# Expert gathers laid as 32 tokens x 4 slots, summed on TensorE alone

## The chip, the cores and the metric

One core of one Trainium2 chip runs the whole program. The metric is the device time in microseconds of one execution; the kernel before took 3313.6 us as the median of three runs (3311.37 to 3314.89). A change of 0.2% is about 6.6 us here.

## The reference, cut to what matters

The program is one decoder layer over 1024 tokens of 1024 features, all in float32. A mixer (sliding-window attention, retention, gates, projections) gives `x1`, and then each token retrieves 128 experts (8 heads x 16), each a row of a "down" and a row of an "up" table:

```
down = jnp.take(expert_down, eb, axis=0)
up = jnp.take(expert_up, eb, axis=0)
act = jax.nn.gelu(jnp.einsum("phkd,pd->phk", down, xb), approximate=False)
return jnp.einsum("phk,phkd->pd", gb * act, up)
...
x = layer_norm(DEEPNORM_ALPHA * x + y, ln_ffn_gain[l], ln_ffn_bias[l])
```

Per token and expert slot: a dot product of `x1` with the down row, a gelu, a factor from the softmax of the scores, and a multiple of the up row that is added up over the 128 slots. The tables are read by index: 1024 tokens x 128 slots x 8 KB is 1.07 GB.

## The kernel before, in words

The tokens are taken in 4 blocks of 256, each of 2 tiles of 128 tokens. The experts of a block are worked on as 128 groups `g`, 64 for each tile; a group is two gathers (PAIR = 2). One gather fetches, for one slot, the rows of all 128 tokens of a tile: partition p is token p, and a row has 2048 numbers, the down row and the up row. The gathers land in a ring of 10 buffers, five places of two (`PLACE` says which place a group uses).

- **POOL** (`gathers`, L333 to L347) issues the gathers in the order of the groups. Ahead of each group it waits until the place's last user is done: `used_before` (L274) names the semaphore, `up_done` of TensorE or `total_step` of VectorE.
- **VectorE** (`dots`, L1024) waits for the landing and takes the dot products with `x1` (L1034), two per group. `body` (L1062) then weaves in, group by group, the additions of `add` (L1038), a part of the "tail" where `g` is in `TAIL_AT`, and parts of the mixer of the next block, spread over groups 9 to 120 by `spread`. VectorE works strictly in the order of this program.
- **ScalarE** (`weigh`, L440) makes the gelu (L446), multiplies by the gate (L449), and writes for each gather a diagonal 128x128 matrix of the factors (L459).
- **TensorE** (`up`, L662) multiplies the diagonal with the up half of the buffer, two matmuls of 512 columns per gather, and adds up in PSUM (L673). It also does the matmuls of the next block's mixer, between the groups.
- 22 of the 128 groups of a block, `ON_VECTOR` (L49: every fourth from 13 to 61 and from 73 to 105), go round TensorE: VectorE adds them into `total` with two scalar_tensor_tensor (L1048), `VECTOR_LAG` = 2 groups after their dot products. `finish` (L989) adds `total` and the PSUM sum, normalizes, and the tile is stored.
- **SP** streams the mixer's weights (35 loads of 1 MB per block, L314).

The "tail" is the choice of experts for tile 1 of the block that is running: 14 parts (8 "rank", 4 "pick", "softmax", "gates"), from group 5 on every fourth group. The same choice for tile 0 is made by the mixer of the block before ("halves", "pick", L898, L915), which ends by copying `x1` (`publish`, L982). `kept_scores` (L177) hands scores from the mixer to the tail. Before block 0 the mixer runs alone and nothing can be gathered. Block 3 has no mixer beside it.

Of the kernel before, what the change touches and what calls it, by code (L numbers as in the profile page):

```python
# [48 lines left out]
ON_VECTOR = [*range(13, TGROUPS, 4), *range(TGROUPS + 9, GROUPS - 22, 4)]  # L49
ON_TENSOR = [g for g in range(GROUPS) if g not in ON_VECTOR]  # L50
VECTOR_LAG = 2
TOTAL_STEPS = TILES + PAIR * len(ON_VECTOR)
# [21 lines left out]
TAIL_AT = [HEAD + 4 * n for n in range(len(TAIL))]  # L74
# [27 lines left out]
C_IDENT, C_DIST, C_RMASK, C_QDEC, C_KDEC, C_IOTA, C_END = np.cumsum([0, P, 2 * P, RH * P, RH * P, RH, TOPK]).tolist()  # L102
# [7 lines left out]
def constants():  # L110
# [12 lines left out]
    c[:, C_IOTA:C_END] = np.arange(TOPK)[None, :]  # L123
# [3 lines left out]
def build(nc, xT_d, xn_d, w_d, keys_d, const_d, par_d, rows_d, out_d):  # L127
    slopes = [float(2.0 ** (-8.0 * (h + 1) / AH)) for h in range(AH)]
    chunk_decay = [float(np.exp(np.float32(P) * g)) for g in log_gammas()]
    with ExitStack() as ctx:  # L130
# [15 lines left out]
        iota = const[:, C_IOTA:C_END]  # L146
# [30 lines left out]
        kept_scores = sb("kept_scores", [P, PH, 2, NK])  # L177
# [17 lines left out]
        gsum = sb("gsum", [P, 2, PH])  # L195
        expert = sb("expert", [P, TILES, SLOTS], U32)
        gate = sb("gate", [P, TILES, SLOTS])
        x1 = sb("x1", [P, TILES, D])
        total = sb("total", [P, D])
# [24 lines left out]
        total_step = sem("total_step")  # L224
# [40 lines left out]
        def on_tensor(b, g):  # L265

            return at(b, len(ON_TENSOR), sum(n <= g for n in ON_TENSOR))

        def on_vector(b, g):

            begun = sum(any(n // TGROUPS == t and n <= g for n in ON_VECTOR) for t in range(TILES))
            return at(b, TOTAL_STEPS, begun + PAIR * sum(n <= g for n in ON_VECTOR))
# [59 lines left out]
        def _(pool):  # L332
            def gathers(b):  # L333
                for g in range(GROUPS):
# [3 lines left out]
                    if used_before(b, g) is not None:  # L338
                        let_go, value = used_before(b, g)
                        pool.wait_ge(let_go, value)  # L340
                        settle(pool)
# [12 lines left out]
        def _(act):  # L354
# [5 lines left out]
            def mixer(b, parts=PARTS):  # L360
                for part in parts:
# [62 lines left out]
                    elif kind == "halves":  # L424
# [6 lines left out]
                        act.activation(kept_scores[:, h].rearrange("p a n -> p (a n)"), bank[:, 2 * NK:], ACT.Copy).then_inc(scores_kept, 1)  # L431
# [8 lines left out]
            def weigh(b, g):  # L440
# [3 lines left out]
                if g - DEPTH in ON_VECTOR:  # L444
                    act.wait_ge(total_step, on_vector(b, g - DEPTH))
# [6 lines left out]
                if g in ON_VECTOR:  # L452
                    return
                n = ON_TENSOR.index(g)
# [41 lines left out]
        def _(pe):  # L496
# [165 lines left out]
            def up(b, g):  # L662

                if g in ON_VECTOR:
                    return
# [3 lines left out]
                pe.wait_ge(diag_ready, on_tensor(b, g))  # L669
                for i in range(PAIR):  # L670
                    buf = buffer(g, i)
                    for n in range(2):
                        last = pe.matmul(acc[:, t, n * 512:n * 512 + 512], diag[:, ON_TENSOR.index(g) % 2, i, :],  # L673
                                         rows[:, buf, 1, n * 512:n * 512 + 512],
                                         start=s0 + i == 0, stop=s0 + i == SLOTS - 1, skip_group_check=True)
# [25 lines left out]
        def _(dve):  # L701
            def mixer(b, parts=PARTS):
# [35 lines left out]
                for part in parts:  # L738
# [170 lines left out]
                    elif kind == "rank":  # L909
                        h = pos[0]  # L910
                        for half in range(2):
                            top16(val[:, half, h, :], idx[:, half, h, :], kept_scores[:, h, half, :],
                                  rest[:, half, :])
                        combine(h)
                    elif kind == "pick":  # L915
# [19 lines left out]
                        ins = dve.scalar_tensor_tensor(out=expert[:, t, slots], in0=part_e[:, 0, :], scalar=float(NK),  # L935
                                                       in1=part_e[:, 1, :], op0=ALU.mult, op1=ALU.add)
                        if q == 3:
                            ins.then_inc(experts_published, 1)
# [8 lines left out]
                    elif kind == "gates":  # L947
# [9 lines left out]
                        dve.tensor_tensor(gate[:, t, :].rearrange("p (h k) -> p h k", h=PH), topv[:, :, :],  # L957
                                               gsum[:, 1, :].unsqueeze(2).to_broadcast([P, PH, TOPK]), ALU.mult).then_inc(step, 1)
                        dve.wait_ge(step, count())
# [21 lines left out]

            def publish(b, t):  # L982
# [6 lines left out]
            def finish(b, t):  # L989
# [9 lines left out]
                dve.wait_ge(up_done, on_tensor(b, TGROUPS * (t + 1) - 1))  # L999
                dve.wait_ge(total_step, on_vector(b, TGROUPS * (t + 1) - 1))  # L1000
                dve.tensor_tensor(out, total[:, :], acc[:, t, :], ALU.add).then_inc(acc_read, 1)
# [20 lines left out]
            MIX_STEPS, TAIL_STEPS, FIN_STEPS = 188, 112, 16  # L1022

            def dots(b, g):  # L1024

                t = g // TGROUPS
                if g % TGROUPS == 0:
                    dve.wait_ge(published, at(b, TILES, t + 1))
                if g >= DEPTH or started(b):
                    dve.wait_ge(gelu_done, at(b, GROUPS, g - DEPTH + 1))  # L1030
                for i in range(PAIR):
                    buf = buffer(g, i)
                    dve.wait_ge(gathered[buf], arrived(b, g))
                    ins = dve.tensor_tensor_reduce(rows[:, buf, 0, :], rows[:, buf, 0, :], x1[:, t, :], 1.0, 0.0,  # L1034
# [3 lines left out]
            def add(b, g):  # L1038

                if g not in ON_VECTOR:  # L1040
                    return
# [112 lines left out]
```

## Time and profile before

| what | us |
|---|---|
| median of three runs without a profile | 3313.6 |
| the profiled execution, own time | 3308.2 |
| its span, first to last instruction | 3306.4 |
| first gather issued | 342.6 |
| last gather issued | 3272.2 |
| VectorE / TensorE busy in the span | 2263.4 / 2766.6 |

The profile shows one execution. The share of the DMA engines is the mean over 16 of them; a share of 1.01 is what the view shows when they are never idle. The row of a line gives busy time, mean duration of one instruction in ns, and the idle time of its engine just before it with what ended it. fp32 matmuls and weight loads stand as two records each.

### The profile page before, as it was taken

How to read it: one execution, taken by the hardware profiler on the slowest of the kernel's cores; microseconds unless marked ns; L12 is line 12 of the kernel's file. 1: busy time of each engine (PE TensorE's matmuls, PEld its weight loads, DVE VectorE, ACT ScalarE, POOL GpSimd, SP SyncE). 2: the span in 40 equal slices, each digit the busy share in tenths (PEclk: the TensorE clock that was granted, in tenths of full speed). 3: DMA queues.
4: the chain of work that ended last, by engine and by line, in shares of the span. 5: the costliest groups of instructions: out<-in, count | busy, mean ns of one | idle time of the engine just before them, and what ended most of it. 6: DMA issues, size and time to landing. Idle time of an engine off the chain costs nothing.

```text
span 3306.4 us, 34871 instructions
## 1 busy us (share of the span) xinstructions
PE 2766.6 (84%) x9920; PEld 1689.0 (51%) x9920; DVE 2263.4 (68%) x5001; ACT 828.0 (25%) x2776; POOL 1134.6 (34%) x1028
## 2 busy tenths in 40 slices
PE   8988688999889788999888888989988975666666
PEld 7877445666555444665655344656654422222222
DVE  2226688855778688865588678775678778866654
ACT  2001143222222234222222224222222322222222
POOL 0000343334333343343333433333333444444442
PEclk9999889999999989999999998999999987788889
DMA  4342899999999999999999999989999999999997
GB/s 167 115 153 98 364 395 390 380 409 426 415 401 395 426 394 374 396 403 423 426 382 406 414 405 361 418 367 423 426 393 403 389 425 415 404 406 420 423 425 332
DMA packets 170559, 1238.81 MB, mean 375 GB/s; under 512 B 18928, under 2 KB 19056, under 8 KB 20208
## 3 DMA queue, kind: packets, MB, share of 16 engines
q0 software_dynamic: 147456, 1073.81, 78.5%
q1 hardware_dynamic: 21744, 158.42, 12.0%
q10 hardware_dynamic: 1152, 4.19, 0.3%
q8 instruction: 84, 1.38, 0.2%
q14 instruction: 123, 1.01, 0.1%
HBM read 1232.16 MB, written 4.19 MB: 374 GB/s over the span
## 4 chain that ended last, share of the span: by engine, by line
PE 36%; DMA 28%; DVE 18%; issue 12%; POOL 3%; ACT 3%; DVEq 0%; POOLq 0%; ACTq 0%; SPq 0%
DMA rows<-rows_dram,expert 28%; PE ps L673 18%; PE ps L530 9%; DVE rows L1034 4%; PE ps L525 3%; POOL rows L344 3%; PE ps L635 2%; DVE total L1048 2%; PE ps L622 1%; DVE rest L718 1%; ACT diag L459 1%; DVE onehot L930 1%; DVE onehot L925 1%; DVE part_e L932 1%; ACT hact L449 1%
## 5 line engine op out<-in xcount | busy, mean ns | idle before, releaser
L673 PE MATMUL ps<-rows,diag 128*128 128x512 f32 x3392 | 1645.0, 637 | 435.7 <-ACT diag L459 435.2
L344 POOL DMA_INDIRECT rows<-rows_dram,expert x1024 | 1134.4, 1108 | 2138.3 <-PE ps L673 818.0
L1034 DVE CUSTOM_DVE_ANT_0 rows<-rows,x 128x1024 f32<-128x1024 f32 x1024 | 1229.3, 1224 | 668.8 <-DMA rows<-rows_dram,expert 632.6
L673 PEld LDWEIGHTS ps<-rows,diag 128*128 128x128 f32 x3392 | 672.4, 204 | 1303.9 <-issue 747.5
L530 PE MATMUL ps<-xT,weights 128*128 128x256 f32 x2880 | 643.3, 382 | 18.0 <-DMA weights<-weights_dram 8.2
L530 PEld LDWEIGHTS ps<-xT,weights 128*128 128x128 f32 x2880 | 550.2, 192 | 124.5 <-issue 44.5
L446 ACT ACTIVATE hact<-hdot 128x2 f32<-128x2 f32 x512 | 103.7, 203 | 1786.8 <-DVE hdot L1034 1786.4
L459 ACT ACTIVATE diag<-const,hact 128x128 f32<-128x128 f32 x848 | 294.2, 394 | 114.9 <-PE ps L673 80.1
L449 ACT ACTIVATE hact<-hact,gate 128x1 f32<-128x1 f32 x1024 | 245.6, 286 | 16.8
L1048 DVE SCALAR_TENSOR_TENSOR total<-rows,hact,total 128x1024 f32<-128x1024 f32 x176 | 225.9, 1284 | 3.6
L525 PEld LDWEIGHTS ps<-weights,xT 128*128 128x128 f32 x1152 | 131.4, 192 | 6.8 <-issue 6.6
L525 PE MATMUL ps<-weights,xT 128*128 128x128 f32 x1152 | 131.8, 275 | 0.0
L635 PE MATMUL ps<-weights,merged 128*128 128x128 f32 x1024 | 120.1, 280 | 10.3 <-DVE merged L861 10.3
L635 PEld LDWEIGHTS ps<-weights,merged 128*128 128x128 f32 x1024 | 119.3, 196 | 17.5 <-DVE merged L861 11.4
L1034 DVE DVE_READ_ACCUMULATOR2_ANT hdot<- 128x1 f32 x1024 | 84.0, 82 | 0.0
L858 DVE SCALAR_TENSOR_TENSOR pick8k<-pick8k,ps 128x512 f32<-128x512 f32 x32 | 21.9, 683 | 63.4 <-PE ps L622 63.4
L622 PE MATMUL ps<-attnT,weights 128*128 128x256 f32 x256 | 60.5, 379 | 0.9 <-ACT pick8k L415 0.9
L622 PE MATMUL ps<-pick8k,weights 128*128 128x256 f32 x256 | 60.5, 379 | 0.0
L379 ACT ACTIVATE pick8k<-pick8k,small 128x256 f32<-128x256 f32 (+1 forms) x64 | 30.9, 483 | 115.2 <-DVE small L773 115.2
L622 PEld LDWEIGHTS ps<-attnT,weights 128*128 128x128 f32 x256 | 48.6, 190 | 17.9 <-issue 12.6
L405 ACT ACTIVATE pick8k<-ps 128x512 f32<-128x512 f32 x40 | 23.4, 586 | 133.2 <-PE ps L530 95.4
L645 PE MATMUL ps<-const,x1n 128*128 128x128 f32 x64 | 13.1, 372 | 46.6 <-DVE x1n L897 46.6
(133 smaller groups left out, 1357.8 us busy)
## 6 DMA issues: line engine op xcount, KB each, us to landing
weights<-weights_dram SPq DMA_DIRECT2D x140, 1024.0 KB, 8.9
rows<-rows_dram,expert POOLq DMA_INDIRECT x1024, 11.4
xT<-xT_dram SPq DMA_DIRECT2D x4, 1024.0 KB, 4.9
x1n<-xn_dram SPq DMA_DIRECT2D x4, 1024.0 KB, 13.2
out_dram<-x ACTq DMA_DIRECT2D x8, 512.0 KB, 9.0
par<-par_dram SPq DMA_DIRECT2D x1, 2308.0 KB, 15.1
const<-const_dram SPq DMA_DIRECT2D x1, 714.0 KB, 8.2
keys<-keys_dram SPq DMA_DIRECT2D x1, 128.0 KB, 14.9
```

Of the source, the lines that this page charges most:

```text
L344: pool.indirect_dma_start(out=rows[:, buf].rearrange("p a d -> p (a d)"), out_offset=None, in_=rows_d, in_offset=bass.IndirectOffsetOnAxis ...
L446: act.activation(hact[:, g % DEPTH, :], hdot[:, g % DEPTH, :], ACT.Gelu).then_inc(gelu_done, 1)
L449: ins = act.activation(hact[:, g % DEPTH, i:i + 1], hact[:, g % DEPTH, i:i + 1], ACT.Copy, scale=gate[:, t, s0 + i:s0 + i + 1])
L459: ins = act.activation(diag[:, n % 2, i, :], ident, ACT.Copy, scale=hact[:, g % DEPTH, i:i + 1])
L525: last = pe.matmul(o, xT[:, k, t * P:t * P + P], w[:, u, k, :], start=k == 0, stop=k == KD - 1)
L530: last = pe.matmul(bank[:, u * NT:u * NT + NT], w[:, u, k, :], xT[:, k, :], start=k == 0, stop=k == KD - 1)
L622: last = pe.matmul(bank[:, side * NT:side * NT + NT], w[:, m % 2, side * 4 + k, :], src[:, k, :], start=k == 0, stop=k == 3)
L635: last = pe.matmul(o, merged[:, k, t * P:t * P + P], w[:, u, k, :], start=k == 0, stop=k == KD - 1)
L673: last = pe.matmul(acc[:, t, n * 512:n * 512 + 512], diag[:, ON_TENSOR.index(g) % 2, i, :], rows[:, buf, 1, n * 512:n * 512 + 512], start= ...
L718: dve.match_replace(scratch, vals[:, 0:8], src, LOWEST).then_inc(step, 1)
L1034: ins = dve.tensor_tensor_reduce(rows[:, buf, 0, :], rows[:, buf, 0, :], x1[:, t, :], 1.0, 0.0, ALU.mult, ALU.add, hdot[:, g % DEPTH, i:i ...
L1048: dve.scalar_tensor_tensor(out=total[:, :], in0=rows[:, buffer(g, i), 1, :], scalar=hact[:, g % DEPTH, i:i + 1], in1=total[:, :], op0=ALU. ...
```

## The change

A gather now fetches 4 slots for 32 tokens: partition 32s + i holds token 32c + i and slot 4q + s, where c is 0 to 3 and counts the gathers of such a four. The sums over the four slots then fall into the matmul: the stationary is 128x32 (four 32x32 diagonals on top of each other, `fold` scaled by the factors), and its product goes to the 32 partitions of quadrant c of the PSUM sum. The two gathers of a group go to two neighbouring quadrants, that is to two column tiles of TensorE, and the loop order takes the two by turns.

All 128 groups go this way: `ON_VECTOR`, `VECTOR_LAG`, `total` and `add` are gone, and POOL waits for `up_done` alone. VectorE gets new work: `deal` puts the indices and the gates of a tile into the new order (16 small copies each, so 32 per tile), and `lay` writes each quadrant of `x1` four times into `laid` (16 copies of 32 partitions x 1024 per tile): ahead of block 0 at once, later in two halves after groups 62, 63, 126 and 127 (`turn_over`). `dots` reads `laid` in place of `x1` and waits for `x1_laid`. The tail is woven in every third group instead of every fourth. `kept_scores` takes the space of `vr` and `swish`. `finish` multiplies `x1` by ALPHA itself.

```diff
-ON_VECTOR = [*range(13, TGROUPS, 4), *range(TGROUPS + 9, GROUPS - 22, 4)]
-VECTOR_LAG = 2
+Q = 32
+NQ = P // Q
...
-TAIL_AT = [HEAD + 4 * n for n in range(len(TAIL))]
+TAIL_AT = [HEAD + 3 * n for n in range(len(TAIL))]
...
+    c[:, C_FOLD:C_END] = np.tile(np.eye(Q), (NQ, 1))
...
-        diag = sb("diag", [P, 2, PAIR, P])
+        diag = sb("diag", [P, 2, PAIR, Q])
...
-            return (total_step, on_vector(b, n)) if n in ON_VECTOR else (up_done, on_tensor(b, n))
+            return at(b, GROUPS, n + 1)
...
-                if g - DEPTH in ON_VECTOR:
-                    act.wait_ge(total_step, on_vector(b, g - DEPTH))
...
-                if n > 1 or started(b):
-                    act.wait_ge(up_done, at(b, len(ON_TENSOR), n - 1))
+                if g > 1 or started(b):
+                    act.wait_ge(up_done, at(b, GROUPS, g - 1))
                 for i in range(PAIR):
-                    ins = act.activation(diag[:, n % 2, i, :], ident, ACT.Copy, scale=hact[:, g % DEPTH, i:i + 1])
+                    ins = act.activation(diag[:, g % 2, i, :], fold, ACT.Copy, scale=hact[:, g % DEPTH, i:i + 1])
...
-                for i in range(PAIR):
-                    buf = buffer(g, i)
-                    for n in range(2):
-                        last = pe.matmul(acc[:, t, n * 512:n * 512 + 512], diag[:, ON_TENSOR.index(g) % 2, i, :],
+                for n in range(2):
+                    for i in range(PAIR):
+                        last = pe.matmul(acc[quadrant((s0 + i) % NQ), t, n * 512:n * 512 + 512], diag[:, g % 2, i, :],
...
+            def deal(to, table):
+                for c in range(NQ):
+                    for s in range(NQ):
+                        ins = dve.tensor_copy(to[quadrant(s)].rearrange("p (q c) -> p q c", c=NQ)[:, :, c],
+                                              table[quadrant(c)].rearrange("p (q s) -> p q s", s=NQ)[:, :, s])
+                return ins
+            def lay(t, first):
+                for c in (first, first + 1):
+                    for s in range(NQ):
+                        ins = dve.tensor_copy(laid[quadrant(s), c, :], x1[quadrant(c), t, :])
+                ins.then_inc(x1_laid, 1)
...
-                dve.tensor_tensor(out, total[:, :], acc[:, t, :], ALU.add).then_inc(acc_read, 1)
+                dve.scalar_tensor_tensor(out=out, in0=out, scalar=ALPHA, in1=acc[:, t, :],
+                                         op0=ALU.mult, op1=ALU.add).then_inc(acc_read, 1)
...
-            def add(b, g):
...
-                    dve.scalar_tensor_tensor(out=total[:, :], in0=rows[:, buffer(g, i), 1, :],
...
+            def turn_over(b, g, more=True):
+                if g % TGROUPS < TGROUPS - 2 or (g >= TGROUPS and not more):
                     return
+                if g % TGROUPS == TGROUPS - 2:
+                    dve.wait_ge(published, at(b, TILES, g // TGROUPS + 2))
+                dve.wait_ge(dots_done, at(b, GROUPS, g + 1))
+                lay((g // TGROUPS + 1) % TILES, g % 2 * PAIR)
...
+            dve.wait_ge(published, 1)
+            lay(0, 0)
+            lay(0, PAIR)
             head(0)
```

## Rows read from the trace of the kernel before

**Rows 1.** The page: busy us of each engine, share of the span, instructions.

```profile
PE 2766.6 (84%) x9920; PEld 1689.0 (51%) x9920; DVE 2263.4 (68%) x5001; ACT 828.0 (25%) x2776; POOL 1134.6 (34%) x1028
```

**Rows 2.** Stretches: us, busy PE, PEld, DVE, ACT, POOL, clock, DMA share, GB/s.

```profile
343.00:3280.00 2937.00, 2463.32 (x8264) 1430.09 (x8264) 2125.93 (x4558) 787.41 (x2676) 1133.99 (x1024) 0.93 0.98 405
1102.00:1870.00 768.00, 679.40 (x2481) 418.18 (x2481) 564.44 (x1250) 209.88 (x698) 285.11 (x257) 0.95 0.98 403
3200.00:3270.00 70.00, 53.12 (x116) 20.50 (x114) 35.73 (x58) 19.37 (x71) 28.71 (x30) 1.00 1.01 427
```

**Rows 3.** Waits of POOL: total us, times, longest.

```profile
POOL rows L344 <- PE ps L673: 818.0, 257, 17.3
POOL rows L344 <- DVE total L1048: 755.9, 85, 17.5
```

**Rows 4.** Stretches again: three of the deepest dips of the DMA share.

```profile
633.00:642.00 9.00, 9.00 (x42) 7.17 (x41) 8.96 (x13) 2.15 (x9) 2.13 (x2) 1.00 0.16 46
1399.00:1406.00 7.00, 7.00 (x33) 5.60 (x32) 6.96 (x10) 1.38 (x5) 1.14 (x1) 1.00 0.33 102
2435.00:2440.00 5.00, 4.52 (x17) 2.26 (x17) 4.93 (x8) 2.34 (x7) 2.50 (x2) 1.00 0.38 115
```

**Rows 5.** Timeline round the second dip: start, us, engine, line, what.

```profile
1379.18 1.23 DVE L1034 CUSTOM_DVE_ANT_0 rows<-rows,x 128x1024 f32<-128x1024 f32 x1 [0.43 <-DMA rows<-rows_dram,expert]
1386.08 3.60 PE L673 MATMUL ps<-rows,diag 128*128 128x512 f32 x8
1401.45 2.60 DVE L1048 SCALAR_TENSOR_TENSOR total<-rows,hact,total 128x1024 f32<-128x1024 f32 x2
1404.85 1.14 POOL L344 DMA_INDIRECT rows<-rows_dram,expert  x1 [12.19 <-DVE total L1048]
```

**Rows 6.** Timeline: what ended the POOL waits of the other two dips.

```profile
639.57 1.14 POOL L344 DMA_INDIRECT rows<-rows_dram,expert  x1 [13.45 <-DVE total L1048]
2436.66 1.56 POOL L344 DMA_INDIRECT rows<-rows_dram,expert  x1 [12.71 <-PE ps L673]
```

**Rows 7.** Groups by line: VectorE's additions and copies, ScalarE's diagonals and factors.

```profile
L1048 DVE SCALAR_TENSOR_TENSOR total<-rows,hact,total 128x1024 f32<-128x1024 f32 x176 | 225.9, 1284 | 3.6
L987 DVE COPY x<-x1n 128x1024 f32<-128x1024 f32 x8 | 6.5, 815 | 1.0 <-DVE topp L724 0.7
L942 DVE COPY gsum<-topv 128x8 f32<-128x8 f32 x8 | 1.4, 176 | 0.0
L459 ACT ACTIVATE diag<-const,hact 128x128 f32<-128x128 f32 x848 | 294.2, 394 | 114.9 <-PE ps L673 80.1 <-ACT hact L449 1.2
L449 ACT ACTIVATE hact<-hact,gate 128x1 f32<-128x1 f32 x1024 | 245.6, 286 | 16.8
```

**Rows 8.** Groups by line: TensorE's sums, and the one product with 64 stationary columns.

```profile
L673 PE MATMUL ps<-rows,diag 128*128 128x512 f32 x3392 | 1645.0, 637 | 435.7 <-ACT diag L459 435.2
L564 PE MATMUL ps<-pick8k,v 128*64 128x512 f32 x64 | 30.9, 605 | 0.0
```

**Rows 9.** Timeline: that product in the prologue, and a weight load of L673.

```profile
51.99 1.93 PE L564 MATMUL ps<-pick8k,v 128*64 128x512 f32 x4
53.86 1.09 PE L554 MATMUL ps<-const,pick8k 128*128 128x128 f32 x8
1501.52 0.19 PEld L673 LDWEIGHTS ps<-rows,diag 128*128 128x128 f32 x1 [0.24 <-issue]
```

**Rows 10.** Timeline of VectorE: a rank part of the tail, first and last instruction.

```profile
1210.93 0.28 DVE L714 MAX8 val<-kept_scores 128x8 f32<-128x128 f32 x1
...
1217.57 0.42 DVE L724 FIND_INDEX8 topp<-topv,rest 128x8 uint32<-128x256 f32 x1
```

**Rows 11.** Timeline: first gather, first dot product, first gather after a release.

```profile
342.58 1.07 POOL L344 DMA_INDIRECT rows<-rows_dram,expert  x1 [342.12 <-DVE expert L935]
348.50 1.23 DVE L1034 CUSTOM_DVE_ANT_0 rows<-rows,x 128x1024 f32<-128x1024 f32 x1 [3.82 <-DMA rows<-rows_dram,expert]
361.17 0.94 POOL L344 DMA_INDIRECT rows<-rows_dram,expert  x1 [4.81 <-PE ps L673]
```

More of the change, by code:

```diff
@@ L175, in build @@
         swish = merged[:, GROUP:, :].rearrange("p a b -> p (a b)").rearrange("p (t n) -> p t n", t=TILES)
-        kept_scores = sb("kept_scores", [P, PH, 2, NK])
+        kept_scores = [half.rearrange("p (h a n) -> p h a n", h=PH // 2, a=2) for half in (
+            vr[:, :, :].rearrange("p t n -> p (t n)"), swish.rearrange("p t n -> p (t n)"))]
         onehot = sb("onehot", [P, 2 * QUARTER, TOPK])
@@ L263, in arrived, with quadrant @@
             return at(b, 16 * PLACE.count(PLACE[g]), 16 * PLACE[:g + 1].count(PLACE[g]))
[L265 to L272, printed above, removed]
+        def quadrant(n):
+            return slice(n * Q, (n + 1) * Q)
         def used_before(b, g):
@@ L430, in mixer @@
                             act.wait_ge(experts_published, at(b, TILES, 0))
[L431 removed]
+                        act.activation(kept_scores[h // 4][:, h % 4].rearrange("p a n -> p (a n)"), bank[:, 2 * NK:], ACT.Copy).then_inc(scores_kept, 1)
                     elif kind == "query":
@@ L911, in mixer @@
                         for half in range(2):
-                            top16(val[:, half, h, :], idx[:, half, h, :], kept_scores[:, h, half, :],
+                            top16(val[:, half, h, :], idx[:, half, h, :], kept_scores[h // 4][:, h % 4, half, :],
                                   rest[:, half, :])
@@ L933, in mixer @@
                         dve.wait_ge(step, count())
-                        ins = dve.scalar_tensor_tensor(out=expert[:, t, slots], in0=part_e[:, 0, :], scalar=float(NK),
+                        ins = dve.scalar_tensor_tensor(out=ranked[:, slots], in0=part_e[:, 0, :], scalar=float(NK),
                                                        in1=part_e[:, 1, :], op0=ALU.mult, op1=ALU.add)
                         if q == 3:
-                            ins.then_inc(experts_published, 1)
+                            ins.then_inc(step, 1)
+                            dve.wait_ge(step, count())
+                            deal(expert[:, t, :], ranked[:, :]).then_inc(experts_published, 1)
                     elif kind == "softmax":
@@ L1019, in finish @@
                 yield
-            MIX_STEPS, TAIL_STEPS, FIN_STEPS = 188, 112, 16
+            MIX_STEPS, TAIL_STEPS, FIN_STEPS = 190, 114, 16
             def dots(b, g):
-                t = g // TGROUPS
-                if g % TGROUPS == 0:
-                    dve.wait_ge(published, at(b, TILES, t + 1))
+                t, first = g // TGROUPS, g % 2 * PAIR
+                if g % TGROUPS < 2:
+                    dve.wait_ge(x1_laid, at(b, 2 * TILES, 2 * t + g % 2 + 1))
                 if g >= DEPTH or started(b):
@@ L1033, in dots @@
                     dve.wait_ge(gathered[buf], arrived(b, g))
-                    ins = dve.tensor_tensor_reduce(rows[:, buf, 0, :], rows[:, buf, 0, :], x1[:, t, :], 1.0, 0.0,
+                    ins = dve.tensor_tensor_reduce(rows[:, buf, 0, :], rows[:, buf, 0, :], laid[:, first + i, :], 1.0, 0.0,
                                                    ALU.mult, ALU.add, hdot[:, g % DEPTH, i:i + 1])
                 ins.then_inc(dots_done, 1)
-            def add(b, g):
-                if g not in ON_VECTOR:
+            def turn_over(b, g, more=True):
+                if g % TGROUPS < TGROUPS - 2 or (g >= TGROUPS and not more):
                     return
-                t, first = g // TGROUPS, on_vector(b, g) - PAIR
-                if g == min(n for n in ON_VECTOR if n // TGROUPS == t):
-                    dve.tensor_scalar(total[:, :], x1[:, t, :], ALPHA, None, ALU.mult).then_inc(total_step, 1)
-                dve.wait_ge(gated, at(b, GROUPS, g + 1))
-                for i in range(PAIR):
-                    dve.wait_ge(total_step, first + i)
-                    dve.scalar_tensor_tensor(out=total[:, :], in0=rows[:, buffer(g, i), 1, :],
-                                             scalar=hact[:, g % DEPTH, i:i + 1], in1=total[:, :],
-                                             op0=ALU.mult, op1=ALU.add).then_inc(total_step, 1)
+                if g % TGROUPS == TGROUPS - 2:
+                    dve.wait_ge(published, at(b, TILES, g // TGROUPS + 2))
+                dve.wait_ge(dots_done, at(b, GROUPS, g + 1))
+                lay((g // TGROUPS + 1) % TILES, g % 2 * PAIR)
             def head(b):
@@ L1067, in body @@
                     dots(b, g)
-                    add(b, g - VECTOR_LAG)
+                    turn_over(b, g, mix is not None)
                     if g in TAIL_AT:
```

38 lines of the change are left out of this document (16 added, 22 removed).

## The prediction

> **What bounds the kernel now.** I read the stretches first, engine by engine: from the first gather (343 us) to the landing of the last (3280 us) the DMA engines work at a mean share of 0.98 and 405 GB/s, where a stretch without a gap shows 1.01 and 427 GB/s [rows 2]. No engine is as full: over the span VectorE is busy for 68% and TensorE for 84% [rows 1]. So the gathers bound these 2937 us, and their bytes do not change. What a change can win is the time in which DMA is idle: (1.01 - 0.98)/1.01 x 2937 = 87 us, give or take 15 for the rounding; (1 - 405/427) x 2937 = 151 us is the most, were the weights beside the gathers to stream as well as gathers alone.
>
> Next I asked where that idle time lies and who causes it. It lies in some forty dips of a few microseconds, such as 9 us at a share of 0.16 [rows 4]. Each ends when POOL issues a gather that it had held back because the place in the ring was not free: 85 waits on VectorE's additions, 8.9 us each, and 257 on TensorE's sums, 3.2 us each [rows 3]. Of the eight deepest dips six end with the first kind [rows 5, 6], so I put two thirds of the idle time, 58 us, down to the additions and 29 us to TensorE. The second dip shows the mechanism. Group 45's last dot product starts at 1379.2, and TensorE has summed the group before it by 1389.7; but group 45 is VectorE's, and VectorE adds it only after two more groups, a rank part and a stretch of the mixer, at 1401.5 to 1404.05. POOL, which goes in order, held the next gather for 12.2 us, and DMA ran dry [rows 4, 5].
>
> **The change part by part.** *Additions removed.* 176 x 1.284 = 226 us of VectorE go, and 8 scalings of a tile at a copy's 0.8, some 6 us [rows 7]. That is not the gain, as VectorE is not the bound; the gain is that every place is now freed by TensorE, a few us after the dots, whatever VectorE does next. Group 45 above would be summed at about 1392, and the dip at 1399 would not open. VectorE's delays still reach the ring through late dots, so I take 50 of the 58 us; bounds 25 and 58.
>
> *TensorE.* Its sums go from 848 to 1024 gathers, as 128x32 stationaries. A group now takes 8 records, 3.60 us less the tail of the last, 0.43 apart: 3.44 us [rows 5, 9]. A product with 64 stationary columns takes 605 ns where 128 take 637, so narrower is not faster by itself [rows 8]. Upper end: 3.44 us per group. Lower end: two column tiles wholly side by side, 1.72. No row shows two tiles at once. I take 2.15: the two records of one matmul follow each other on their tile, and in order only the second of one tile runs beside the first of the next, so 8 records fill 5 slots of 0.43. I lean to the low side because the two outputs share neither stationary columns nor PSUM partitions. The mixer's own work is 2766.6 - 1645.0 = 1122 us for four blocks [rows 1, 8], 280 each. In a block of 768 us TensorE had 106 x 3.44 + 280 = 645 us at full clock, 679 at the granted 0.95 (a mean of stretches at its two levels, 1.2 and 2.4 GHz), which is what is shown busy [rows 2]. After: 128 x 2.15 + 280 = 555, so the other kind of dip shrinks too: 29 us to about 20, a gain of 9 (bounds 0 and 25).
>
> Here two rules of the Trainium skill speak against the change. Switching between a 128x64 product and full ones costs nothing much in the trace: four records from 51.99 leave room for the next at 53.71, and it starts at 53.86, at most 0.15 us later [rows 9]. The Trainium skill ("TensorEngine Tiling (Array Packing)", Tiling Modes) says that a change of tiling mode drains TensorE. And the loads of stationaries of L673 sit inside a stream spaced 0.43 us, so they cost nothing [rows 5, 9]. The Trainium skill ("TensorE: Matmul & The Clock Gate", Part 3) says that a load runs beside matmuls only on other row groups, and column tiles share all rows; by that rule each of the 8 loads would come on top of the sum, at most 8 x 0.19 = 1.5 us per group as an estimate of mine, still under the pace of DMA.
>
> *ScalarE.* 848 diagonals of 394 ns become 1024 of between 286 (128x1) and 394 [rows 7]: at some 0.31, 317 us against 334. Nothing, hidden under the waits for dots: ScalarE is busy for 25% [rows 1]. It now waits for the sum of group g - 2 in every group; behind that wait stand its gelus and the mixer's copies, and a quicker TensorE ends it sooner.
>
> *`lay`.* 16 copies per tile, 128 in all. A copy of 128x1024 takes 0.82 us [rows 7]; with 32 partitions the ends are the 0.18 of a tiny copy and the 1.28 of an addition; I take 0.8, since nothing shows that fewer partitions are quicker. That is 6.4 us after each of two neighbouring groups, at the seven changes of tile. Behind it on VectorE stand the next dots, and behind those everything that frees the ring. A rank part is a burst of the same size, 7.1 us [rows 10], and one of these is absorbed while two close together make a dip; a group lasts 768/128 = 6.0 us. Two groups here take 2 x (2 x 1.23 + 6.4) = 17.7 us against 12 [rows 2, 5]. I charge 2.5 us for each of the seven, 17 us (bounds 0 and 50).
>
> *`deal`.* 256 copies at about 0.18 [rows 7], 46 us of VectorE, 2.9 us at a time: hidden by the ring, save in the prologue. VectorE's balance is 2263 - 232 + 102 + 46 = 2179 us, less than before. *Denser tail*: the same work in groups 5 to 44; the additions that stood there (0.65 us per group) are gone and the rank parts rise from 7.1/4 to 7.1/3 per group at most, +0.6: even, 0 (bounds 0 and 15). *`kept_scores`* in other memory, `finish` with one operand swapped: nothing; order on VectorE covers both. No DMA is added or moved, and SP's queue is untouched; POOL has the same 1024 issues.
>
> *Prologue.* The first gather waits for one `deal`, +2.9 us. The first dots wait for `lay`: they were at 348.5; now the experts are there 3 us later, then come the gates, 2.9 of `deal` and 12.8 of `lay`, about 365. The ten free buffers carry DMA some 25 us, and the first release comes 12.7 us after the first dots [rows 11], some 6 us after the ring is empty but with a queue in flight. I charge 6 in all (bounds 3 and 16).
>
> **The sum**: -50 - 9 + 17 + 6 + 0 = -36 us on 3308.2, the profiled execution's own time, is 3272. The median of the runs is 5.4 us above that execution, so I say 3278.
>
> **The rivals.** *TensorE's tiles do not run side by side* (the change then does not do what its words say). TensorE would need 128 x 3.44 + 280 = 720 us per block, 758 at a clock of 0.95, against 768: it becomes the bound in the three blocks with a mixer, from about 3.4 us per group on. Before, it stood idle for 89 us of a block [rows 2]; if half of that stays, as it works in order behind the mixer's waits, a block takes 758 + 45 = 803, +35 x 3 = +105; with none, -10 x 3. The middle, with `lay` and the prologue, is about 3350, slower. For it: no row shows two tiles at once. Against it: disjoint columns and partitions. *`lay` and the tail eat the gain*: at 7 us for each change of tile (49), 16 in the prologue and 15 for the tail, the sum is -59 + 80, cut to about 0 where waits overlap: 3310. For it: deep dips come after long stretches of VectorE; against it: the bursts come when the tail is over. *More than the sum*: all 87 us come back and `lay` is hidden, 3308 - 87 + 6 + 5 = 3232; within the likeliest case, its lower end.
>
> **How the numbers follow.** A measurement can tell 0.2%, 6.6 us. The likeliest case has a chance of 0.72, with 3235 to 3308 as its own range; the rival of TensorE 0.18, that of the bursts 0.10. Faster: nearly all of the first, 0.70. Same: most of the third and a little of the others, 0.10. Slower: the second and a little of the third, 0.20. The range for 8 in 10 runs from the end of the first case to the middle of the second: 3232 to 3350.
>
> **What would show it.** Right: POOL has no waits on VectorE; records of L673's successor start in pairs; the DMA share from first to last gather is 0.99 or more; dips are left round groups 62 to 65 and 126 to 130. Wrong: records that start 0.43 apart one by one and a TensorE at 95% in the stretches with a mixer (the first rival), or dips of over 5 us at every change of tile (the second). A share of 0.99 with no gain in time would mean that DMA itself got slower with the new order of rows, which I hold for unlikely.

## The result, and the profile after

The changed kernel takes 3302.3 us (median of eleven runs, 3294.1 to 3305.0) beside 3310.7 of the kernel before on the same chip: a ratio of 0.997 (95% interval 0.9961 to 0.9979). It is shorter by 0.3%, where I forecast 1.1%. Its profiled execution took 3298.05 us, with a span of 3295.9.

The page's engine line of the changed kernel, to be read beside [rows 1]:

```profile
PE 2288.4 (69%) x10624; PEld 1242.1 (38%) x10624; DVE 2182.9 (66%) x5201; ACT 807.9 (25%) x2952; POOL 1160.3 (35%) x1028
```

The waits of POOL, as in [rows 3], are of one kind now besides the prologue's; no gather waits for VectorE's additions any more, but the waits on TensorE have grown from 818.0 to 1485.8 us:

```profile
POOL rows L344 <- PE ps L666: 1485.8, 328, 18.5
POOL rows L344 <- DVE expert L983: 346.1, 1, 346.1
```

Groups by line answer to [rows 7, 8]: the sums, the diagonals, the laying out of `x1`, and one half of the deal:

```profile
L666 PE MATMUL ps<-rows,diag 128*32 128x512 f32 x4096 | 1089.7, 750 | 808.2 <-ACT diag L454 807.7
...
L454 ACT ACTIVATE diag<-const,hact 128x32 f32<-128x32 f32 x1024 | 272.8, 313 | 57.4 <-PE ps L666 41.3
...
L991 DVE COPY laid<-x 32x1024 f32<-32x1024 f32 x128 | 87.6, 685 | 2.2
...
L983 DVE COPY expert<-ranked 32x32 uint32<-32x32 uint32 x128 | 26.7, 209 | 1.9
```

The timeline of TensorE shows two groups (start, length, line, count of records), with the weight loads of the first:

```profile
1498.64 4.05 PE L525 MATMUL ps<-xT,weights 128*128 128x256 f32 x18
1502.62 1.91 PE L666 MATMUL ps<-rows,diag 128*32 128x512 f32 x8
...
1510.18 3.63 PE L666 MATMUL ps<-rows,diag 128*32 128x512 f32 x8 [5.65 <-ACT diag L454]
...
1502.62 0.14 PEld L666 LDWEIGHTS ps<-rows,diag 128*32 128x32 f32 x4 [0.33 <-issue]
1503.08 0.12 PEld L666 LDWEIGHTS ps<-rows,diag 128*32 128x32 f32 x2 [0.31 <-issue]
1503.51 0.12 PEld L666 LDWEIGHTS ps<-rows,diag 128*32 128x32 f32 x2 [0.31 <-issue]
```

Eight records take 1.91 us, against 3.60 for eight full ones [rows 5]: two at a time, so four places of 0.43 us and the tail of the last. The second group, after 5.65 us without work, takes 3.63; the stretches below give its granted clock as 0.51, the level of 1.2 GHz, and that of the first as 1.00, 2.4 GHz.

Stretches of the changed kernel, columns as in [rows 2]: the two groups, the blocks with a mixer, the whole of the gathers, and the full rate.

```profile
1502.60:1504.50 1.90, 1.90 (x9) 0.38 (x8) 1.87 (x3) 0.00 (x0) 0.00 (x0) 1.00 1.05 435
1510.18:1513.80 3.62, 3.62 (x8) 0.55 (x8) 1.01 (x1) 0.43 (x1) 1.52 (x2) 0.51 1.01 414
...
1102.00:1870.00 768.00, 553.40 (x2664) 310.59 (x2660) 545.66 (x1302) 203.63 (x740) 287.79 (x258) 0.86 0.99 404
...
343.00:3274.00 2931.00, 1989.40 (x8976) 985.95 (x8976) 2047.42 (x4764) 769.02 (x2855) 1160.12 (x1024) 0.83 0.99 407
3200.00:3260.00 60.00, 35.19 (x96) 5.80 (x96) 29.64 (x48) 14.88 (x62) 29.17 (x25) 0.73 1.01 422
```

Here lies the puzzle. DMA's share rose to 0.99, as hoped, TensorE is far from full, and yet the gathers' phase is hardly shorter. The last row says why: where the DMA engines have no gap at all they now move 422 GB/s, where they moved 427 before [rows 2]. The page's GB/s row, 40 slices of the span, shows the same all along; first the kernel before, then the changed one:

```profile
GB/s 167 115 153 98 364 395 390 380 409 426 415 401 395 426 394 374 396 403 423 426 382 406 414 405 361 418 367 423 426 393 403 389 425 415 404 406 420 423 425 332
```

```profile
GB/s 167 115 153 89 343 377 380 421 421 421 404 416 408 409 378 353 419 421 421 421 398 421 401 415 354 404 421 421 418 400 421 374 422 421 417 421 408 422 421 320
```

Before, the ceiling was 426 and few slices reached it. After, fifteen of the 40 slices stand at 421 or 422: the ring seldom runs dry, but its ceiling is 1.3% lower, and 1.3% of 2915 us (first to last gather, 346.6 to 3261.1) is 38 us.

### The profile page after: what moved, and what is told of

It reads as the page before. It is cut to its first block, busy times and chain, and to the rows that moved or that the text cites. A ratio compares the mean times of both kernels' runs of the same rounds, so it can differ in the third digit from the quotient of the medians.

```text
span 3295.9 us, 36582 instructions
## 1 busy us (share of the span) xinstructions
PE 2288.4 (69%) x10624; PEld 1242.1 (38%) x10624; DVE 2182.9 (66%) x5201; ACT 807.9 (25%) x2952; POOL 1160.3 (35%) x1028
## 3 DMA queue, kind: packets, MB, share of 16 engines
q14 instruction: 123, 1.01, 0.1%
## 4 chain that ended last, share of the span: by engine, by line
DMA 39%; PE 24%; DVE 19%; issue 12%; ACT 4%; POOL 2%; DVEq 0%; POOLq 0%; ACTq 0%; SPq 0%
DMA rows<-rows_dram,expert 38%; PE ps L666 10%; PE ps L525 8%; DVE rows L1046 4%; POOL rows L344 2%; PE ps L520 2%; PE ps L630 2%; PE ps L617 1%; DVE rest L711 1%; DMA weights<-weights_dram 1%; DVE laid L991 1%; ACT diag L454 1%; DVE onehot L918 1%; DVE onehot L923 1%; DVE part_e L925 1%
## 5 line engine op out<-in xcount | busy, mean ns | idle before, releaser
L344 POOL DMA_INDIRECT rows<-rows_dram,expert x1024 | 1160.1, 1133 | 2101.5 <-PE ps L666 1485.8
L1046 DVE CUSTOM_DVE_ANT_0 rows<-rows,laid 128x1024 f32<-128x1024 f32 x1024 | 1226.6, 1224 | 726.6 <-DMA rows<-rows_dram,expert 697.5
L666 PE MATMUL ps<-rows,diag 128*32 128x512 f32 x4096 | 1089.7, 750 | 808.2 <-ACT diag L454 807.7
L666 PEld LDWEIGHTS ps<-rows,diag 128*32 128x32 f32 x4096 | 204.9, 125 | 1552.0 <-ACT diag L454 1119.1
L525 PE MATMUL ps<-xT,weights 128*128 128x256 f32 x2880 | 664.3, 390 | 29.6 <-DMA weights<-weights_dram 10.7
L454 ACT ACTIVATE diag<-const,hact 128x32 f32<-128x32 f32 x1024 | 272.8, 313 | 57.4 <-PE ps L666 41.3
L520 PEld LDWEIGHTS ps<-weights,xT 128*128 128x128 f32 x1152 | 132.2, 194 | 15.3 <-issue 15.1
L991 DVE COPY laid<-x 32x1024 f32<-32x1024 f32 x128 | 87.6, 685 | 2.2
L651 PE MATMUL ps<-keys,attnT 128*128 128x128 f32 x256 | 44.7, 328 | 57.3 <-ACT attnT L358 56.6
L651 PEld LDWEIGHTS ps<-keys,attnT 128*128 128x128 f32 x256 | 37.9, 227 | 83.5 <-ACT attnT L358 56.0
L754 DVE SCALAR_TENSOR_TENSOR pick8k<-const,ps 128x256 f32<-128x256 f32 (+1 forms) x64 | 22.5, 401 | 57.5 <-PE ps L538 55.3
```

The source lines that it names most:

```text
L344: pool.indirect_dma_start(out=rows[:, buf].rearrange("p a d -> p (a d)"), out_offset=None, in_=rows_d, in_offset=bass.IndirectOffsetOnAxis ...
L454: ins = act.activation(diag[:, g % 2, i, :], fold, ACT.Copy, scale=hact[:, g % DEPTH, i:i + 1])
L520: last = pe.matmul(o, xT[:, k, t * P:t * P + P], w[:, u, k, :], start=k == 0, stop=k == KD - 1)
L525: last = pe.matmul(bank[:, u * NT:u * NT + NT], w[:, u, k, :], xT[:, k, :], start=k == 0, stop=k == KD - 1)
L651: last = pe.matmul(bank[:, (t * 2 + half) * P:(t * 2 + half + 1) * P], queryT[:, half, t * P:t * P + P], keys[:, half, :], start=True, sto ...
L666: last = pe.matmul(acc[quadrant((s0 + i) % NQ), t, n * 512:n * 512 + 512], diag[:, g % 2, i, :], rows[:, buffer(g, i), 1, n * 512:n * 512 ...
```

## The experiments

Times are medians; ratios are to the kernel before on the same chip, with their 95% intervals.

### What lowered the ceiling

Four theories: the new order of rows (32 tokens x 4 slots, so that the rows of one gather come from four slots), the reads of TensorE from the ring, a deeper queue of gathers, or the place of the ring. The last comes from the allocation: buffers are laid one after another, and `const`, which lies ahead of the ring, has 32 more columns, the `fold`. In the compiled programs the ring begins at byte 58,112 of each partition before the change and at 58,240 after, 128 bytes further.

**The rows of a slot from four heads** (changed kernel):

```diff
-                                              table[quadrant(c)].rearrange("p (q s) -> p q s", s=NQ)[:, :, s])
+                                              table[quadrant(c)][:, s * Q:(s + 1) * Q])
```

> The changed kernel, but the four slots of a gather come from four different heads (slots q, q+32, q+64, q+96 in place of 4q to 4q+3); work and result stay the same. In the changed kernel the DMA engines, when never idle, move 421 GB/s where they moved 427 before. Theory of the rows: a token's neighbouring slots in one head share half of their index, so their rows lie in one megabyte or whole megabytes apart, are fetched at the same moment and get in each other's way. Then this run shows 427 GB/s in stretches without a gap, packets of 309 ns at the median, and about 3302 - 35 = 3267 us. Theories of the addresses in SBUF, of TensorE's reading and of the deeper queue: still 421 GB/s, 3302 us give or take 5.

Measured: 3299.9 us, 0.9965 (0.9951 to 0.9978). With another choice of the rows that share a gather the full rate is still 421.

```profile
3200.00:3260.00 60.00, 34.83 (x100) 5.65 (x101) 29.96 (x49) 14.57 (x60) 28.42 (x24) 0.74 1.01 421
```

**The order of TensorE's matmuls** (changed kernel):

```diff
-                for n in range(2):
-                    for i in range(PAIR):
+                for i in range(PAIR):
+                    for n in range(2):
```

> The changed kernel with the loops of up exchanged: both halves of one gather first, then those of the other, so that successive matmuls stay on one column tile. Theory of TensorE's reading: two tiles side by side read the ring twice as fast and delay DMA's writes; with one at a time the rate comes back to 427 GB/s, and the time falls to some 3270 us unless the slower sums cost it again. The others: 421 GB/s. For the sums: a group's 8 records, 1.91 us in the changed kernel where the two tiles alternate, take about 3.2 us; the time rises by 5 to 40 us if TensorE's speed matters to the ring, and stays within 5 us if it does not.

Measured: 3298.0 us, 0.9958 (0.9945 to 0.9972), a rate of 421 again, and 748 ns for a record of the sums against 750. The slower group that was expected, 3.2 us, did not come:

```profile
1511.45 1.92 PE L666 MATMUL ps<-rows,diag 128*32 128x512 f32 x8 [0.54 <-ACT diag L454]
```

The two tiles ran side by side in this order too, so TensorE read the ring as fast as before, and this run does not test the theory. The shift by 512 bytes below does.

**The kernel before, moved by 128 bytes** (nothing of the change):

```diff
-C_IDENT, ..., C_IOTA, C_END = np.cumsum([0, ..., RH, TOPK]).tolist()
+C_IDENT, ..., C_IOTA, C_PAD, C_END = np.cumsum([0, ..., RH, TOPK, 32]).tolist()
```

> The kernel before with 32 unused columns at the end of const, so that everything behind it, the ring first of all, lies 128 bytes further on, as in the changed kernel. Theory of the addresses: DMA's rate without a gap falls from 427 to 421 GB/s and the time rises by some 30 to 40 us to 3345. The others: 427 GB/s and 3311 us, no difference.

Measured: 3335.9 us, 1.0077 (1.0053 to 1.0102), slower by 25 us (30 to 40 were expected), with 32 columns that nothing reads. The full rate falls from 427 to 420:

```profile
343.00:3311.00 2968.00, 2459.09 (x8271) 1425.89 (x8272) 2129.20 (x4565) 789.48 (x2679) 1126.87 (x1024) 0.93 0.98 402
3200.00:3260.00 60.00, 42.59 (x89) 16.77 (x88) 31.86 (x50) 15.82 (x58) 27.80 (x28) 0.94 1.01 420
```

**The changed kernel, moved on to 512 bytes**:

```diff
-C_IDENT, ..., C_FOLD, C_END = np.cumsum([0, ..., TOPK, Q]).tolist()
+C_IDENT, ..., C_FOLD, C_PAD, C_END = np.cumsum([0, ..., TOPK, Q, 96]).tolist()
```

> The changed kernel with 96 more unused columns at the end of const, so that everything behind const lies 512 bytes (not 128) further than in the kernel before: the ring of gathered rows begins at byte 58,624 of each partition, against 58,112 before and 58,240 in the changed kernel; nothing else differs. Theory (the place of the buffers took back the gain of the change): the full rate of the gathers, seen in stretches in which the DMA engines are all busy, is 427 GB/s again instead of 421, and the time is 3302 - 24 = about 3278 us (3270 to 3284), a ratio of 0.988 to 0.991 to the kernel before. Rival (the change itself slows the gathers, and the 128 bytes only do so in the kernel before): the rate stays at 421 and the time at 3298 to 3304 us.

Measured: 3273.3 us, 0.9864 (0.9849 to 0.988). The rate is back, and with it the gain:

```profile
GB/s 169 116 155 78 334 385 371 426 427 427 423 398 420 419 391 348 425 426 427 425 392 427 405 415 353 400 426 427 424 392 426 386 424 427 423 427 412 427 427 323
```

```profile
343.00:3250.00 2907.00, 1986.85 (x8976) 988.91 (x8976) 2049.19 (x4766) 769.54 (x2857) 1157.03 (x1024) 0.84 0.99 410
3180.00:3240.00 60.00, 32.96 (x98) 5.62 (x96) 29.72 (x50) 14.67 (x61) 28.71 (x24) 0.79 1.01 428
```

The two changed kernels differ by 96 unused columns and by 0.997/0.9864 = 1.0107, 35 us; their own medians differ by 29 us, as they ran on two chips and the kernel before took 3319.0 us on the second. The kernel before suffered by 25 us. That it suffered less may be because it lets DMA run dry more often; no run shows that. The new order of rows, TensorE's reads and the queue of gathers are those of the change, at 428 GB/s: the other three theories fall here.

**Moved on to 256 bytes** (32 columns in place of the 96):

> The changed kernel with 32 more unused columns at the end of const: the ring begins at byte 58,368, that is 256 bytes further than before; 58,368 is a multiple of 512, and the place of the kernel before, 58,112, is 256 off such a multiple. Theory (a multiple of 256 bytes is enough): 427 GB/s and 3270 to 3284 us, as with a shift of 512. Rival 1 (the slow places are all but those 256 off a multiple of 512): 421 GB/s or less and 3298 us or more. Rival 2 (a multiple of 512 is better still): a rate above 428 and less than 3268 us.

Measured: 3275.5 us, 0.9863 (0.9848 to 0.9879), 427 GB/s. A multiple of 256 is enough.

**The ring moved, with all behind it, but not what lies ahead**, by an unused buffer between the weights and the ring:

```diff
+        spacer = sb("spacer", [P, 96])
         rows = sb("rows", [P, RING, 2, D])
```

> The changed kernel with an unused buffer of 384 bytes between the weights and the ring: the ring and all behind it lie 512 bytes further than before, const, par, keys and weights stay where the changed kernel has them, 128 bytes further than before (par, keys, weights). Theory (the ring's own place decides): 427 GB/s and the time of the shift by 512 within 5 us, 3270 to 3284. Rival (the weights' place, whose transfers run beside the gathers, decides): 421 GB/s and 3298 us or more.

Measured: 3275.3 us, 0.9866 (0.9851 to 0.9881), 427 GB/s. The place of the weights, whose transfers run beside the gathers, does not matter here. The buffers behind the ring moved in every one of these runs; that the ring itself decides, as the place where the gathers land, is argued from that and not tested apart.

**64 bytes past a multiple of 256** (48 columns):

> The changed kernel with 48 more unused columns at the end of const: the ring begins at byte 58,432, that is 64 past a multiple of 256, where the changed kernel's own place is 128 past one. Theory (only multiples of 256 bytes are fast): the full rate is 421 GB/s or lower, and 3295 to 3310 us. Rival (what is off by 128 is bad, what is off by 64 is not): 427 GB/s and 3270 to 3280 us.

Measured: 3300.1 us, 0.9969 (0.9954 to 0.9985), a full rate of 421 to 422. 64 bytes off are as dear as 128.

**The kernel before, moved by 256 bytes** (64 columns):

> The kernel before with 64 unused columns at the end of const: everything behind const lies 256 bytes further, the ring at 58,368, a multiple of 256 again (the shift by 128 cost 0.77%). Theory (the place against a multiple of 256 decides, not the shift nor the longer const): 427 GB/s and a ratio of 0.998 to 1.002. Rival (any shift or the longer const costs): 1.005 to 1.01.

Measured: 3314.0 us, 1.0005 (0.9994 to 1.0017), 428 GB/s. Neither moving nor a longer `const` costs anything by itself.

So the place against 256 bytes is what decides: a ring that begins at a multiple of 256 bytes takes gathers at 427 or 428 GB/s (three places, 58,112, 58,368 and 58,624), one that begins 64 or 128 bytes past it at 420 to 422 (the change itself and the four kernels with edits there). The Trainium skill ("DMA: Bandwidth & Descriptors", How a descriptor splits into AXI transactions) says that a transaction has to start at a multiple of 256 bytes, so that a descriptor with another start begins its first one below it and pays for bytes it does not use. The Trainium skill words this for bytes that are fetched; I carry it over to the side where a gather lands. By that count a row of 8192 bytes then costs (128 + 8192)/32 = 260 beats in place of 256, which I estimate at 1.6%, 420 GB/s; the runs at 128 bytes agree with 420 to 422. At 64 bytes the same count gives 258 beats, some 424, and there the run differs: it shows 421 to 422, no better than at 128.

### The parts of the sum

**No additions on VectorE, full stationaries** (the kernel before with an empty `ON_VECTOR`; `finish` scales `x1` as in the change):

```diff
-ON_VECTOR = [*range(13, TGROUPS, 4), *range(TGROUPS + 9, GROUPS - 22, 4)]
+ON_VECTOR = []
```

> The kernel before, gathers of 128 tokens and 128x128 diagonals as they were, but with no group on VectorE: all 128 groups of a block are summed on TensorE, and finish multiplies x1 itself. TensorE then needs 128 x 3.44 + 280 = 720 us per block of 768. Theory of the additions (my prediction): POOL's waits on VectorE and the dips after them go, but TensorE's queue takes their place: 3290 to 3330 us. Rival: TensorE becomes the bound, 3350 us or more. Theory of the deeper queue: more gathers under way at once slow DMA to 421 GB/s here too; theories of rows, addresses and column tiles: 427 GB/s.

Measured: 3325.8 us, 1.0045 (1.0029 to 1.006), slower, at a full rate of 427. In the blocks with a mixer TensorE is busy for 730 of 768 us:

```profile
1102.00:1870.00 768.00, 730.46 (x2650) 444.48 (x2649) 504.28 (x1190) 219.24 (x728) 277.30 (x254) 0.98 0.98 397
```

So taking the additions from VectorE pays only because the sums became cheap. My first rival is seen here at work: its 720 us per block at full clock are these 730. The cost is 15 us, inside the rival's own ends for three blocks, -30 and +105, and below their middle of +37.

**The laying out with a quarter of the copies** (at the place of the shift by 512):

```diff
-                    for s in range(NQ):
-                        ins = dve.tensor_copy(laid[quadrant(s), c, :], x1[quadrant(c), t, :])
+                    ins = dve.tensor_copy(laid[:, c, :], x1[:, t, :])
```

> The changed kernel with the ring 512 bytes further than before, and x1 laid out by one copy of 128 partitions for each c instead of four copies of 32 (leaves out that every quadrant gets the tokens of all four: the dot products are taken with other rows of x1). It issues 16 copies a pass of the block less by 12 for each tile, 32 copies x 685 ns against 128 x 685 ns: 66 us less work on VectorE. Theory (the copies stand beside the gathers, but a part of them makes VectorE late at the turn of the tile): 3 to 12 us less than the kernel with the same place and four copies. Rival (the prediction's term, 17 us for the laying out, was right): 13 to 20 us less. Rival (all hidden): within 3 us.

This kernel leaves out that every quadrant gets the tokens of all four, so its result is another one. Measured: 3263.3 us, 0.9833 (0.9819 to 0.9846). Against 0.9864 that is 0.3%, 10 us for 66 us of copies: within what the first theory expected, with intervals that just part. Most of the copies are hidden; the prediction's 17 us for all of them was of the right order.

**The ranking parts closer, in the kernel before**:

```diff
-TAIL_AT = [HEAD + 4 * n for n in range(len(TAIL))]
+TAIL_AT = [HEAD + 3 * n for n in range(len(TAIL))]
```

> The kernel before, with the ranking parts three groups apart instead of four, as in the change; nothing else of the change. Theory (the pace of the tail is worth nothing, the prediction's term of 0): within 0.15% of the kernel before. Rival (the closer parts bunch VectorE's work): 0.1 to 0.5% slower, up to the prediction's bound of 15 us.

Measured: 3329.7 us, 1.0056 (1.0038 to 1.0074): 18.5 us for one number, at a full rate of 427. My theory fell: the prediction had 0 for it, and 15 at most. One stretch, in the kernel before and then in this run, and the gather that POOL held there:

```profile
1270.00:1305.00 35.00, 30.11 (x92) 17.26 (x93) 26.52 (x63) 15.05 (x47) 11.83 (x11) 0.85 0.87 337
```

```profile
1270.00:1305.00 35.00, 22.93 (x59) 12.70 (x60) 29.96 (x73) 13.28 (x39) 8.45 (x7) 0.76 0.72 284
1293.60 1.14 POOL L344 DMA_INDIRECT rows<-rows_dram,expert  x1 [12.11 <-DVE total L1048]
```

In this run a rank part is followed at once by a whole softmax of the mixer's attention scores, and VectorE takes no dot product for 14 us, from 1273.8 to 1287.9; in this stretch of the kernel before, dot products lie between the two. The same happens once in each block with a mixer. Over the three stretches (from 505 us for 30 us, from 1270 and from 2040 for 35 us each) DMA's mean shares are 0.90, 0.87 and 0.85 before and 0.67, 0.72 and 0.71 here. Against a share of 1.01 that is 14 us lost before and 31 here: about 17 of the 18.5 us.

**In the changed kernel: three and a half groups apart** (at the place of the shift by 512):

```diff
-TAIL_AT = [HEAD + 3 * n for n in range(len(TAIL))]
+TAIL_AT = [HEAD + 7 * n // 2 for n in range(len(TAIL))]
```

> The changed kernel with the ring 512 bytes further than before and the ranking parts three and a half groups apart on average (5, 8, 12, 15, ...) instead of three; all else as in the change. Theory (the closer pace costs the changed kernel what it cost the kernel before, 0.56%, and half a step gives half of it back): 0.2 to 0.4% less than the kernel with the same place and pace 3, that is a ratio to the kernel before of 0.982 to 0.985 against 0.9864. Rival (without the additions VectorE has room, and the pace costs the changed kernel nothing): 0.985 to 0.988.

Measured: 3246.7 us, 0.9807 (0.9794 to 0.9821), the fastest kernel of this study: 0.9807/0.9864 = 0.9942, 19 us less than with a pace of three by the ratios (27 us by the medians, on two chips), and more than the theory expected. The mean rate over the gathers is 414, and the waits of POOL on TensorE, which were 1471.1 us with a pace of three at the same place, are shorter:

```profile
POOL rows L344 <- PE ps L666: 1435.2, 345, 19.3
```

```profile
343.00:3222.00 2879.00, 1990.50 (x8972) 987.27 (x8974) 2046.00 (x4764) 769.62 (x2855) 1168.16 (x1024) 0.84 0.99 414
3150.00:3210.00 60.00, 34.34 (x98) 5.67 (x96) 29.75 (x50) 15.49 (x64) 28.83 (x25) 0.74 1.01 427
```

The traces show the meeting of bursts here too. With a pace of three at the same place, a rank part runs into the first half of a softmax and no dot product is taken from 1207.1 to 1217.4; with three and a half there are dot products between them. The stretch with a pace of three, then with three and a half:

```profile
1200.00:1235.00 35.00, 20.04 (x77) 10.60 (x78) 29.56 (x75) 12.71 (x43) 5.63 (x6) 0.64 0.83 322
```

```profile
1205.00:1240.00 35.00, 24.62 (x98) 13.26 (x99) 30.58 (x79) 17.51 (x57) 13.12 (x12) 0.80 0.97 382
```

**Four groups apart, and the mixer begun later** (same place; the scores that the ranking reads lie in buffers that the mixer writes again, so it may not begin as early):

```diff
-TAIL_AT = [HEAD + 3 * n for n in range(len(TAIL))]
-MIX_START = 9
+TAIL_AT = [HEAD + 4 * n for n in range(len(TAIL))]
+MIX_START = 13
```

> The changed kernel with the ring 512 bytes further than before, the ranking parts four groups apart as in the kernel before, and the mixer's parts begun four groups later (group 13 instead of 9), since the scores of the ranking lie in buffers that the mixer writes again. Theory (the pace of three costs as much as in the kernel before): 0.4 to 0.6% less than with pace 3, a ratio of 0.980 to 0.983. Rival (the pace costs the changed kernel nothing, or the mixer's parts squeezed into 108 groups instead of 112 take it back): 0.985 to 0.989.

Measured: 3275.2 us, 0.989 (0.9875 to 0.9905), no better than a pace of three, as the rival expected; mean rate 409.

```profile
343.00:3255.00 2912.00, 1991.38 (x8972) 987.11 (x8974) 2045.04 (x4763) 770.40 (x2855) 1161.49 (x1024) 0.84 0.98 409
```

```profile
1250.61 1.02 POOL L344 DMA_INDIRECT rows<-rows_dram,expert  x1 [15.10 <-PE ps L666]
```

Here a rank part and a whole softmax meet again: no dot product from 1231.0 to 1245.0, a gather held for 15.1 us, and a DMA share of 0.10 from 1244 to 1252; the block after shows the same wait at 2009.86. So the pace matters, by some 19 us, but wider is not simply better: what counts in these traces is whether a rank part meets a long part of the mixer. How much of the 19 us that is, and whether the mixer in 108 groups took back some of it, stays open: no run had the pace of four with the mixer's start unmoved.

## Why the prediction was wrong, step by step

**What failed** is one sentence of the part on `deal`: "No DMA is added or moved". With "their bytes do not change" it made 427 GB/s a constant. No gather was added, but the landing place of each moved by 128 bytes, the full rate fell to 421 or 422, and that took 29 to 35 us of the gain. At a place with the old remainder the change gives 0.9864; on the 3313.6 us of the forecast that is 3268.5 (3264 to 3274), where I had 3278. The diff had the move in plain sight, a wider `C_END` ahead of the ring.

**What bounds the kernel: right.** DMA did, and does so even more.

**Additions: right in kind, size not shown.** The waits on VectorE are gone, all 85, but most of their time came back as waits on TensorE (1485.8 us against 818.0), which itself waits for ScalarE's diagonals and so for the dots. Without the additions and with full stationaries the time rose by 15 us, so the 50 us of this term and the 9 of the next cannot be had one by one.

**TensorE: right in kind, the gain a little low.** The tiles run wholly side by side, 1.91 us a group where I took 2.15: records start in pairs, in four places and not the five that I counted. The forecast of 555 us per block came out at 553, but at a mean granted clock of 0.86 and not 0.95, so it agrees partly by luck. Neither of the two rules that spoke against the change shows a cost. The first group after the mixer starts at 1502.62, while the record before is said to end at 1502.69. The Trainium skill's drain at a change of mode ("TensorEngine Tiling (Array Packing)", Tiling Modes) cannot be seen in this row. The eight loads lie inside the 1.91 us. The Trainium skill's rule that loads run beside matmuls only on other row groups ("TensorE: Matmul & The Clock Gate", Part 3) would have put up to 1.5 us on top, by my estimate, and these rows differ from it.

**`lay`: right size.** 685 ns a copy for 0.8, and 10 us for three quarters of them.

**`deal` and prologue: right.** 209 ns for 0.18 us; the first gather comes 4.0 us later and the first dot product at 363.9, where I had 365. The timeline there:

```profile
343.12 3.20 DVE L983 COPY expert<-ranked 32x32 uint32<-32x32 uint32 x16
346.60 1.19 POOL L344 DMA_INDIRECT rows<-rows_dram,expert  x1 [346.14 <-DVE expert L983]
...
348.10 3.83 DVE L983 COPY gate<-weighed 32x32 f32<-32x32 f32 x16
...
352.70 11.17 DVE L991 COPY laid<-x 32x1024 f32<-32x1024 f32 x16
...
363.90 1.23 DVE L1046 CUSTOM_DVE_ANT_0 rows<-rows,laid 128x1024 f32<-128x1024 f32 x1
```

**Denser tail: mis-sized.** I balanced VectorE's mean load per group and got "even, 0". The kernel before pays 18.5 us for the same edit, and the changed one wins 19 by half a group more. A mean load says nothing on bursts that fall together: a rank part and a softmax that meet stop the dot products for 14 us. Since the sum still came out 9 us short of the 45 us gained at the good place, additions and TensorE together may have given about 45 + 10 + 5 + 19 = 79 us against my 59; that is an estimate by difference over runs on several chips, not shown.

**The rivals.** The first did not happen: the records go in pairs. Its sum is also short in the prediction: the middle of -30 and +105, with 23 us for the laying out and the prologue, makes 3374 and not 3350. The second gave 3310, near the 3302 measured, but mostly by luck. At the changes of tile it asked for dips of over 5 us each; the trace shows three shorter ones in seven (shares of 0.75 and 0.53 over 3 us from 1120 and from 1885, 0.48 over 4 us from 2966). Of its other half, the tail, the trace does show dips (0.24 over 7 us from 1229, 0.31 over 8 us from 1994). The loss that hid the gain was the lower ceiling, which this rival did not have.

**What would show it.** I had written that a share of 0.99 without a gain would mean a DMA made slower by the new order of rows. The sign was the right one to look for; the cause I named is excluded, as the same rows come at 428 GB/s at another place of the ring.

## What to carry to other kernels

A buffer that grows moves all that is allocated behind it: when a transfer-bound kernel changes its constants, look at where the landing buffers begin and keep their remainder, here against 256 bytes. When a change seems to do nothing, compare the full rate in a stretch without gaps ahead of looking for new waits; an edit of unused columns tells in one run. And if two streams of bursts share an engine that works in order, try their spacing on the chip and look in the trace for the longest stretch without the operation that frees the buffers, as a mean load per group does not price it.

## What the runs showed of the hardware that I had not expected

- Gathers of 8 KB rows lose 1.2 to 1.6% of their rate (420 to 422 for 427 GB/s) if the landing place is 64 or 128 bytes past a multiple of 256.
- Two 128x32 stationaries on neighbouring column tiles run wholly side by side, in either order of the four matmuls of a pair: 8 records in 1.91 us.
- A copy of 1024 numbers takes 685 ns on 32 partitions, and on 128 partitions 692 in the changed kernel (L999) and 695 in the run with a quarter of the copies: split by quadrants, a copy costs nearly four times the whole one. The 815 of [rows 7] is a mean that only the kernel before and the runs made from it show (750 to 815); why is not shown.
